# Another order of the projection pieces of the next head pair in a hybrid decoder step

## What was changed

The order of the pieces is another, and two waits count the reads of W and A in that order: first the three of W, then the three of A.

```diff
-PIECES = "K0 K1 K2 W0 A0 R0 W1 A1 H0 W2 A2 R1 H1 R2 H2 V0 V1 V2 G0 G1 G2".split()
+PIECES = "K0 K1 K2 W0 R0 W1 R1 W2 H0 R2 A0 H1 V0 A1 H2 V1 A2 V2 G0 G1 G2".split()
...
                 elif kind in "WA":
-                    pe.wait_ge(th_read, 6 * q + 2 * j + "WA".index(kind) + 1)
+                    pe.wait_ge(th_read, 6 * q + 3 * "WA".index(kind) + j + 1)
...
                 if n == 6:
-                    act.wait_ge(th_read, 6 * q + 5)
+                    act.wait_ge(th_read, 6 * q + 3)
                     nc.scalar.activation(sig[:, :], sig[:, :], ACT.Copy, scale=0.5, bias=0.5).then_inc(sig_ready, 1)
```

## The computation

```python
def a_layer(...):
    xn = rms_norm(h, norm_g)
    proj = concatenate([prev_xn[:, None, :], xn], axis=1) @ w_in
    cur = proj[:, 1:, :n_sh]
    mixed = cur + (proj[:, :-1, :n_sh] - cur) * mu
    mem_q, gate = split(proj[:, 1:, n_sh:], [W_MEM], axis=-1)
    r, k, v, wd, ad, vd = split(mixed, ...)
    log_w = -softplus(-(w0 + tanh(wd) @ w_up)) - 0.5
    decay = exp(-exp(log_w))
    a = sigmoid(a0 + ad @ a_up)
    kk = k * k_k
    kk = kk / maximum(sqrt(sum(kk * kk, axis=-1, keepdims=True)), 1e-12)
    k = k * (1.0 + (a - 1.0) * k_a)
    s, o = wkv_scan(s0, r, decay, k, v, kk, a)
    ...
    y = concatenate([o, mo], axis=-1) * silu(gate)
    return h + y @ w_out, ...
```

## Baseline

| | before |
|---|---|
| median of three runs | 2189.68 us |
| the profiled execution, its own time | 2188.56 us |
| its span in the profile | 2186.9 us |
| TensorE busy | 2063.0 us, 94% |
| TensorE weight loads | 1374.1 us, 63% |
| VectorE busy | 890.2 us, 41% |
| ScalarE busy | 640.9 us, 29% |
| GpSimd busy | 318.7 us, 15% |
| granted TensorE clock, mean | 0.982 |

### Its profile

How to read it: one execution, slowest core, us unless ns; L and a number is a source line. 1 busy time by engine, 2 the same in 40 slices (tenths; PEclk the granted TensorE clock), 3 DMA queues, 4 the chain that set the end, 5 groups by cost and what they waited for, 6 DMA issues and landing times. The chain is left out here.

```text
span 2186.9 us, 46809 instructions
## 1 busy us (share of the span) xinstructions
PE 2063.0 (94%) x20638; PEld 1374.1 (63%) x20638; DVE 890.2 (41%) x1760; ACT 640.9 (29%) x1483; POOL 318.7 (15%) x279
## 2 busy tenths in 40 slices
PE   6999999999999999998899899999999899799997
PEld 3577586686785776965454455655556566566664
DVE  3254363452453633622322340317223488743232
ACT  5332322222223312312222322222222366621111
POOL 0000020020110100202001012211101167411110
PEclk9999999999999999999899999999999999899998
DMA  7010010010000100100801211210020100276762
GB/s 272 17 35 12 11 33 22 11 43 21 31 13 20 32 22 11 33 21 16 300 0 54 87 58 61 94 74 1 10 87 29 59 1 1 104 260 210 238 221 78
DMA packets 53949, 147.82 MB, mean 68 GB/s; under 512 B 11587, under 2 KB 21123, under 8 KB 52468
## 3 DMA queue, kind: packets, MB, share of 16 engines
q1 hardware_dynamic: 43764, 103.97, 14.0%
q0 software_dynamic: 9984, 40.87, 5.4%
HBM read 123.58 MB, written 21.24 MB: 66 GB/s over the span
## 5 line engine op out<-in xcount | busy, mean ns | idle before, releaser
L756 PE MATMUL psum<-xT,rw_w 128*128 128x384 f32 (+1 forms) x1152 | 396.9, 486 | 2.8 <-PEq L169 2.8
L756 PEld LDWEIGHTS psum<-xT,rw_w 128*128 128x128 f32 x1152 | 207.9, 191 | 118.3 <-issue 9.3
L2100 PE MATMUL psum<-kvq_w,xT 128*128 128x384 f32 x384 | 124.6, 487 | 0.0
L1294 DVE SCALAR_TENSOR_TENSOR rwkv_xs<-psum,rwkv_pc,rwkv_xsc 128x64 f32<-128x64 f32 x90 | 25.5, 284 | 231.5 <-PE psum L973 231.5
L2100 PE MATMUL psum<-spare,xT 128*128 128x384 f32 x352 | 114.3, 487 | 1.5 <-PEq L169 1.5
L724 POOL DMA_DIRECT2D out<-rwkv_s x6 | 5.7, 953 | 741.5 <-ACT rwkv_out_p L1124 741.5
L1103 ACT COPY rwkv_r_sb<-psum 128x64 f32<-128x64 f32 x96 | 20.3, 212 | 318.4 <-PE psum L955 286.2
L2100 PEld LDWEIGHTS psum<-kvq_w,xT 128*128 128x128 f32 x384 | 72.9, 190 | 50.7 <-issue 0.8
L2100 PEld LDWEIGHTS psum<-spare,xT 128*128 128x128 f32 x352 | 66.8, 190 | 47.6 <-issue 1.7
L1553 PE MATMUL psum<-xT,gate_w 128*128 128x384 f32 (+1 forms) x288 | 94.0, 475 | 1.8 <-PEq L169 1.8
L1477 PE MATMUL psum<-xT,y_r 128*128 128x512 f32 (+1 forms) x180 | 86.8, 615 | 7.3 <-DMA y_r<-gated 7.3
(11 more groups left out here) (450 smaller groups left out, 3962.4 us busy)
## 6 DMA issues: line engine op xcount, KB each, us to landing
kp<-in_cache_k SPq DMA_DIRECT2D x64, 384.0 KB, 4.0
xT<-in_cache_v POOLq DMA_DIRECT2D x48, 384.0 KB, 4.4
rw_w<-in_w_in SPq DMA_DIRECT2D x28, 512.0 KB, 4.1
gate_w<-in_cache_v POOLq DMA_DIRECT2D x16, 384.0 KB, 5.6
front_w<-in_mem_w_kv SPq DMA_DIRECT2D x2, 2048.0 KB, 14.1
x_rows<-in_x_p SPq DMA_DIRECT2D x8, 512.0 KB, 13.8
h<-in_x_p SPq DMA_DIRECT2D x8, 512.0 KB, 13.3
residual<-h POOLq DMA_DIRECT2D x8, 512.0 KB, 3.2
```

The source lines that it names most:

```text
L756: mm = pe.matmul(out, w[:, load % 2, k, :], xT[:, k, a:b], start=(k == 0), stop=(k == KC - 1))
L2100: mm = pe.matmul(bank[0:r, j % 6, 0:W], xT[:, k, n * P:n * P + r], w[i % 2][:, k, :], start=(k == 0), stop=(k == KC - 1))
```

## On the chip

The kernel now needs 0.61% more time.

| | before | after |
|---|---|---|
| median | 2191.24 us (4 runs) | 2203.18 us (4 runs) |
| ratio to before, 95% interval | | 1.0061, 1.0046 to 1.0076 |
| span of the profiled execution | 2186.9 us | 2201.6 us |
| TensorE busy | 2063.0 us | 2080.4 us |
| first pair, from the start of W0 to the first copy at L1091 | 57.5 us | 60.5 us |

What follows compares the result with a forecast made beforehand. The prediction took TensorE to bound the kernel where the change acts. It summed 2189.7 + 9 for lost sharing and half-row switches - 3.4 for the wait to about 2195 us, with 8 chances in 10 between 2187 and 2202.

Steps and rivals of the forecast that it cites:

- TensorE bounds this part: From 60 to 900 us TensorE's waits sum to a few microseconds, so changes to its work show nearly one for one.
- a wait of 0.68 us for VectorE's read of R0 goes in five head pairs: Eight parts of R1 now stand between R0 and the piece that retakes its bank: 3.4 us back.
- readers on ScalarE and VectorE keep enough distance: These readers keep enough distance in the new order; sigmoid and scan stay in their steps of the recurrence; no time added.
- W and A share their time and lose that when they stand apart: W and A pieces on different row halves run together; apart they cost 1.24 us more for a head pair.
- the half-row shape costs 0.3 us more: Entering and leaving a half-row piece six times instead of three may cost some 0.3 us more for a head pair.
- The subtraction 1.30 - 0.85: Two 384-column pieces apart, priced like lone head sums, against a W and A together: 0.45 us more for two pairs.
- The strongest other side: A lone W or A costs only half of 0.85 us, so nothing is lost: 2186 us; no chance of its own given.

## Looking back

### Why the prediction was wrong

The main cause of the loss: before, the W and the A piece stood side by side and read different halves of the array's rows, and ran in the time of one, 0.85 us for both. The change puts other work between them, and each then holds TensorE for 0.84 us alone, from its start to the start of the next piece. Per head pair, W0 to W2 and A0 to A2 took 0.85 + 0.84 + 0.74 = 2.43 us before and take 4 x 0.84 + 2 x 0.73 = 4.82 us after: 2.39 us more, 14.3 us over six head pairs. TensorE has next to no idle time there, 11 of the 735 us from 151 to 886 us after the change, so all of it shows. Most of it is lost sharing: in a run in which A read W's rows and nothing else was changed, a pair took 1.48 us and not 0.85, these pieces took 1.80 us more for a head pair, 10.8 us over six, and the kernel took 0.43% more time. The rest, 3.5 us, goes with the changes of shape, which the new order has around six lone pieces and the old one around three pairs.

- Forecast: TensorE bounds this part, and its work shows nearly one for one. Right: the stretches with the reordered work grew by 12.8 us of the 13 us that the kernel lost.
- Forecast: a wait of 0.68 us for VectorE's read of R0 goes in five head pairs, 3.4 us. Right: it is gone from the waits, and an order that removed it and kept each W beside its A took 0.15% less time than before.
- Forecast: readers on ScalarE and VectorE keep enough distance, so no new wait arises. Right: the waits of TensorE show none.
- Forecast: W and A share their time and lose that when they stand apart, 1.24 us for a head pair, and the half-row shape costs 0.3 us more, about 9 us in all. Right in kind, too small in size, and this is the step that failed: the two cost 16.9 us. A lone half-row piece was priced like the lone head sum, 0.65 us, a full-row piece between full-row pieces; measured, the lone piece takes 0.84 us. The subtraction 1.30 - 0.85 set two pieces without a change of shape against a pair that has one on each side, and so priced the sharing at 0.45 us for a pair where the run on the same rows shows 1.48 - 0.85 = 0.63 us: 7.4 us over all where 10.8 were lost. The 0.3 us for the shape had no row behind it: 1.8 us over all where 6.1 were lost. With W and A on all 128 rows in the order of after, the lone piece took 0.65 us, and the kernel about 9 us less than the change.
- Where the 6.1 us for the shape lie: 3.5 us in the W and A pieces themselves, as said, and 2.6 us in the full-row pieces beside them, which the prediction left out. A full-row piece of 384 columns, a head sum, holds TensorE for 0.65 us between full-row pieces, 0.75 with one neighbour of another shape and 0.85 with two. The kernel before had shown that: the first head sum, between two half-row pieces, held it for 0.85 us, and the second, between full-row ones, for 0.65. In the traces the change goes with when weights are loaded. Between full-row pieces the first weight load of a lone piece starts 0.27 us ahead of its matmul; a half-row piece there has its weight load start with its matmul, and so has the full-row piece behind it. That this is the reason for the 0.1 us on each side isn't shown by itself.
- The terms add up. In one recurrence W and A hold TensorE 2.39 us longer and the full-row pieces beside them 0.39 us longer, and the wait with the product ahead of it is 0.75 us shorter: 2.03 us, and the recurrence took 2.04 us more. Over all six head pairs this is 14.3 + 2.6 - 3.7 = 13.2 us, against 12.8 us in the stretches; stages with the same instructions differ by that much and more.
- The strongest other side, a lone piece at half of 0.85 us, is answered by the row of the first pair after: 0.84 us.

The Trainium skill, "TensorEngine Tiling (Array Packing)", section Tiling Modes, says that changing the tiling mode drains TensorE, while moving between tiles of one mode doesn't. The traces agree: 0.84 us between full-row pieces on half the rows, 0.65 us on all. The Trainium skill's page "TensorE: Matmul & The Clock Gate", section "Why this matters for your kernels", says that a matmul on few rows takes as long as a full one, and that the gain lies in tiles that run at once. By that rule the second piece beside the first is nearly free; the trace agrees, with 0.85 us for two and 0.84 us for one. For a lone half-row piece among full-row ones the measurement decides: 0.84 us, and not the 0.65 us of a full one.

### What to carry to other kernels

Where matmuls use only half the rows of the array, look at what stands beside each: two neighbours on different rows are had for the price of one, and work moved between them is paid for twice, by the lost sharing and by the switch of shape. A wait that stands in the profile can be taken away without that, by moving the pieces around the pair rather than through it: that order was 0.15% faster than before. But the two neighbours must be free to start together: where the second had to wait for its bank, it held TensorE for 0.84 us more. Price a piece by the start of its successor, and by a row of its own shape between the same kinds of neighbours; the row of another shape that the prediction took was 0.19 us too low.

### What the runs showed of the hardware

- Two float32 products of 64 rows on different row halves took 0.85 us together, and one alone 0.84 us; on the same half the two took 1.48 us.
- A half-row product of 384 columns between full-row ones took 0.84 us, the same product over all 128 rows 0.65 us: more rows, less time.
- A full-row piece of 384 columns took 0.65 us between full-row pieces, 0.75 us with one neighbour of another shape and 0.85 us with two. In the recurrence after the change, a single part of R0 stands between products of 64 by 64 and a W, and holds TensorE from 223.38 to 224.22, 0.84 us:

```profile
223.38 0.91 PE L756 MATMUL psum<-xT,rw_w 128*128 128x384 f32 x2
224.22 0.91 PE L764 MATMUL psum<-lora,up 64*128 64x384 f32 x2
```
